# Three instead of four buffers for split weights, and two more for loads, in a hybrid decoder layer

## The diff under test

`SLOTS` goes from 4 to 3 and `RAW` from 16 to 18. A unit's halves thus wait for the unit three before it. `raw_parts`, which takes the memory of `w_hi` and `w_lo` after the split weights, has 6 buffers instead of 8; `raw`, open from the first load on, has 18 instead of 16. The sum stays 41 (and `raw_early`), and the program order of every engine is kept.

```diff
@@ -97,8 +97,8 @@
         low_counts[low_on_pool(u)] += 1
         low_count.append(low_counts[low_on_pool(u)])
 
-    SLOTS = 4
-    RAW = 16
+    SLOTS = 3
+    RAW = 18
     LATE_RAW = 3
     MORE_RAW = 2 * DC * S // D
     LAST_RAW = 6
```

## The program it belongs to

```python
proj = jnp.einsum('bsd,dn->bsn', x, w_in[l])
fq, fk, fv, ff, mq, mk, mv, lx, lg = jnp.split(proj, IN_SPLITS, axis=-1)
log_f = jax.nn.log_sigmoid((ff + b_fgate[l]).astype(jnp.float32))
y_fox = fox_attention(heads(fq, N_FOX), heads(fk, N_FOX), heads(fv, N_FOX), log_f)
y_moba = moba_attention(heads(mq, N_MOBA), heads(mk, N_MOBA), heads(mv, N_MOBA))
h_lru = rglru_branch(lx, conv_w[l], conv_b[l], w_rgate[l], b_rgate[l],
                     w_igate[l], b_igate[l], lru_lambda[l])
y_lru = jax.nn.gelu(lg) * h_lru
y = jnp.concatenate([y_fox, y_moba, y_lru], axis=-1)
y = headwise_rmsnorm(y, out_norm_g[l])
mix = jnp.einsum('bsm,md->bsd', y, w_out[l])
x = layer_norm(ALPHA * x + mix, ln1_g[l], ln1_b[l])
hid = jax.nn.silu(jnp.einsum('bsd,df->bsf', x, w_ffn_gate[l])) * jnp.einsum('bsd,df->bsf', x, w_ffn_up[l])
ffn = jnp.einsum('bsf,fd->bsd', hid, w_ffn_down[l])
x = layer_norm(ALPHA * x + ffn, ln2_g[l], ln2_b[l])
```

## Where the time went without the edit

| what | value |
|---|---|
| time, median of 3 runs | 227.74 us (227.48 to 228.03) |
| profiled execution, time | 228.63 us |
| its span, slowest core (7) | 226.9 us |
| spans of all cores | 220.8 to 226.9 us |
| PE busy | 211.5 us (93%) |
| DVE / ACT / POOL busy | 83.3 / 62.7 / 26.4 us |
| chain that ended last | PE 66%, DMA 16%, DVE 10% |
| mean DMA rate | 242 GB/s, 55.02 MB |

### Profiler output for the unedited kernel

One profiled execution on the slowest core, in us unless ns is written; L12 is line 12 of the kernel. 1 busy time (PEld: TensorE's weight loads), 2 busy tenths in 40 slices (PEclk: granted clock), 3 DMA queues, 4 the chain that ended last, 5 costly groups with the idle time before them and its releaser, 6 DMA issues.

```text
span 226.9 us, 2883 instructions; the slowest of 8 cores (220.8 to 226.9 us)
## 1 busy us (share of the span) xinstructions
PE 211.5 (93%) x1150; PEld 148.9 (66%) x1150; DVE 83.3 (37%) x170; ACT 62.7 (28%) x111; POOL 26.4 (12%) x39
## 2 busy tenths in 40 slices
PE   6499999999999996999999999999999999999970
PEld 6278337789988784988999675876546364554310
DVE  1574049847474779432221324401100101010125
ACT  4541147656962523153020212300000000000120
POOL 7200037300000033335030000000000000000000
PEclk9969888898889999699899999998888888888897
DMA  7999999999600000079982199999999999999931
GB/s 194 288 318 336 337 323 342 318 305 326 253 1 0 0 3 0 0 149 307 331 325 92 25 293 321 323 334 332 314 353 342 314 328 325 352 333 333 357 122 46
DMA packets 16349, 55.02 MB, mean 242 GB/s; under 512 B 2000, under 2 KB 2256, under 8 KB 16336
## 3 DMA queue, kind: packets, MB, share of 16 engines
q1 hardware_dynamic: 16336, 54.84, 74.5%
HBM read 54.57 MB, written 0.26 MB: 242 GB/s over the span
## 4 chain that ended last, share of the span: by engine, by line
PE 66%; DMA 16%; DVE 10%; SPq 4%; issue 1%; ACT 1%; DVEq 0%
PE psum L1255 18%; PE psum L1084 9%; DMA raw<-in_w_k 9%; DMA raw<-in_w_dn 8%; PE psum L1070 5%; PE psum L1069 5%; PE psum L1071 5%; SPq L447 4%; PE psum L1129 3%; PE psum L1020 3%; PE psum L1021 3%; PE psum L1022 3%; PE psum L1030 2%; DVE xc L779 2%; PE psum L1101 2%; PE psum L1154 2%
## 5 line engine op out<-in xcount | busy, mean ns | idle before, releaser
L1020 PE MATMUL psum<-x_hi,w_hi 128*128 128x512 f32 x56 | 23.7, 422 | 0.4 <-DVE w_lo L388 0.4
L1069 PE MATMUL psum<-w_hi,x_hi 128*128 128x390 f32 (+1 forms) x64 | 23.3, 364 | 0.0
L1255 PE MATMUL psum<-raw,x_t 128*64 128x256 f32 x168 | 22.7, 429 | 0.0
L1022 PE MATMUL psum<-x_hi,w_lo 128*128 128x512 f32 x56 | 22.7, 405 | 0.0
L1021 PE MATMUL psum<-x_lo,w_hi 128*128 128x512 f32 x56 | 22.7, 405 | 0.0
L1070 PE MATMUL psum<-w_lo,x_hi 128*128 128x390 f32 (+1 forms) x64 | 22.3, 349 | 0.0
L1071 PE MATMUL psum<-w_hi,x_lo 128*128 128x390 f32 (+1 forms) x64 | 22.3, 349 | 0.0
L716 ACT ACTIVATE silu<-psum 128x256 f32<-128x256 f32 (+1 forms) x6 | 2.2, 366 | 67.2 <-PE psum L1264 67.2
L388 POOL TENSOR_TENSOR w_lo<-raw,w_hi 128x780 fp32r<-128x780 f32 (+1 forms) x8 | 15.3, 1923 | 40.5 <-ACT w_hi L550 40.5
L1255 PEld LDWEIGHTS psum<-raw,x_t 128*64 128x64 f32 x168 | 14.1, 153 | 7.7 <-issue 1.1
L550 ACT ACTIVATE w_hi<-raw 128x1024 fp32r<-128x1024 f32 (+2 forms) x16 | 15.1, 946 | 9.7 <-DMA raw<-in_w_k 5.8
(11 more groups left out here) (179 smaller groups left out, 315.5 us busy)
## 6 DMA issues: line engine op xcount, KB each, us to landing
raw<-in_w_gu SPq DMA_DIRECT2D x21, 512.0 KB, 16.1
raw<-in_w_qg SPq DMA_DIRECT2D x8, 512.0 KB, 15.1
raw<-in_w_o SPq DMA_DIRECT2D x8, 512.0 KB, 18.0
raw_more<-in_w_gu SPq DMA_DIRECT2D x8, 512.0 KB, 13.7
raw_more<-in_w_dn SPq DMA_DIRECT2D x8, 512.0 KB, 15.5
raw<-in_w_dn SPq DMA_DIRECT2D x8, 512.0 KB, 19.0
raw<-in_w_k SPq DMA_DIRECT2D x6, 512.0 KB, 16.0
raw_late<-in_w_gu SPq DMA_DIRECT2D x6, 512.0 KB, 15.2
```

Source lines behind the costliest of these rows:

```text
L1020: nc.tensor.matmul(dst, part(w_hi, w)[:, at], x_hi[:, c, :], start=c == 0, stop=False)
L1022: last = nc.tensor.matmul(dst, part(w_lo, w)[:, at], x_hi[:, c, :], start=False, stop=c == DC - 1)
L1069: nc.tensor.matmul(dst, x_hi[:, c, rows], part(w_hi, w)[:, at], start=c == 0, stop=False)
L1255: last = nc.tensor.matmul(psum[rows_of(h), B_GU + t % 2, side * FB:(side + 1) * FB], x1_t[:, c, :], tile[:, at:at + FB], start=c == 0, sto ...
```

## On the chip

Slower: a run takes 2.4% more time than it did.

The kernel takes 233.38 us (median of 4 runs, 232.98 to 233.57) where the kernel before takes 227.88 us on the same chip: ratio 1.0241, 95% interval 1.0214 to 1.0268, or 5.5 us more. The profiled execution took 233.57 us, with a span of 231.9 us on its slowest core (4) and 227.1 to 231.9 us on all.

The account below looks back on a forecast made before the run. The prediction took TensorE as the bound, busy 211.5 of 226.9 us. 227.7 + 6.6 of waits - 1.2 from earlier loads gave 233.1 us, lowered to 232.2 us for clock and overlap; range 229.6 to 234.0.

Parts of the forecast that it names:

- deduction for the clock: From the 233.1 us sum to 232.2 us: idle TensorE time may return as higher granted clock, and small stalls may partly overlap.
- The wait at the gates: Second pair of gate matmuls: fourth value unit's copy waits, then table load and sigmoid; TensorE stalls 2.8 us.
- The crowding before the second score: Square root, value halves and keys of pair 1 crowd together on ScalarE and VectorE: about 0.7 us, an estimate.
- The turned probabilities: ScalarE step at 77.16, on the chain, starts some 1.75 us later because the last key unit's copy waits.
- the mean squares: In front of the mean squares at 97.08, the same pattern makes TensorE wait about 1.3 us.
- The gain of the earlier loads: Last stage: two 0.5 MB loads leave earlier, cutting 3.2 us off the last stream; 1.2 us gained from real TensorE waiting.
- The way to the other side: Stalls before 120 us shrink to 1.5 us, earlier loads give full 3.0 us: 226.2 us; faster by over 0.2%, chance 0.06.

## Afterwards

### Why the prediction was right, and where its terms were off

The forecast was 232.2 us, slower, with a sum of 233.1 us before a deduction for the clock; 233.38 us was measured.

**The main cause is the order of ScalarE's work.** With three pairs of halves the copy that rounds a weight unit waits for a matmul later in TensorE's order than before, and everything behind that copy waits with it. This is shown by moving copies alone, on a second chip, at the same three pairs and 18 buffers: with one copy moved behind two sigmoids the ratio to the kernel before fell from 1.0241 to 1.0055, with all moved (and one residual half on VectorE) to 0.9872. The same moves with four pairs gave 1.0004. With three pairs, the old order and no more buffers for loads it was 1.0411. That copies would wait, and in which places, is what the forecast said, for all of them but one (below).

**The wait at the gates** was forecast as 2.8 us, from a copy, a table load and a sigmoid. On cores at full clock the stretch from the first gate matmul to the first score (a product of queries and keys) grew by 3.2 us (12.0 to 15.3 us), and moving the one copy took back 3.0. The mechanism and nearly the size were right. Missing was what TensorE's clock did after the wait: on six of eight cores it fell to half for some microseconds, which made that stretch 1.6 to 2.9 us longer still.

**The crowding before the second score** was given 0.7 us and measured 2.6 us. This term was mis-sized: it left out the copy of K 1, which stands ahead of the table load, exponentials and tangents of the decay. In the kernel before (core 7) it waited for nothing:

```profile
48.98 1.05 ACT L550 ACTIVATE w_hi<-raw 128x1024 fp32r<-128x1024 f32 x1
```

After, on core 4, it waited 4.75 us, the longest of the seven such waits, for the last matmul of the value unit three before it, and started at 57.09 us. Counted from the first score that is 0.3 us after it, and before it was 3.5 us ahead of it. What stands behind that copy moved with it, down to the value halves, which at full clock start 13.5 us after the first score, where they started 9.7 us after it before. Of these 3.8 us TensorE lost 2.6; the other 1.2 us were absorbed. The chain of waits of the kernel after runs from this copy through the table load at 58.16 us to the second score. No run moved this copy alone; with all copies moved the stretch was back at 18.9 us.

**The turned probabilities** (1.75 us forecast) cost 1.3 us, and **the mean squares** (1.3 us forecast) 1.6 us. Both came where they were said to be, each behind a copy that waits.

So the waiting was 8.6 us at full clock, where the forecast had 6.6. That the sum still came out is luck: two terms that it did not size, of opposite sign, left nearly the forecast amount. The slowest core of the kernel before was not at full clock. Its granted clock was 0.81 from 52 to 66 us and again for some us near 40 and 113 us, and 0.50 from 91 to 94 us, and from the gates to the last value unit it took 87.4 us, where a core at full clock took 83.2. That loss of 4.3 us did not recur after the change, while the fall at the gates added 2.9: 8.6 + 2.9 - 4.3 = 7.2 us, as measured (94.7 - 87.4). The slowest core after also began its gates 1.2 us earlier, so its last stage started 6.0 us later. The deduction of 0.9 us supposed that idle time of TensorE comes back as a higher clock. The mean clock was in fact higher after (0.962 on the slowest core, 0.892 before), but no run ties this to the idle time: on the second chip the kernel with four pairs and the moved copies, which has none of these waits, ran at a mean clock of 0.959 to 0.981. At the gates the clock fell after the idle time.

**The gain of the earlier loads**, 1.2 us forecast, is net 1.0 us from slowest core to slowest core and 1.9 us by the median. The first chip alone cannot separate this from the clock of the last stage, which was 0.81 to 0.88 before and 1.00 on six of eight cores after. On the second chip, with all copies moved, the same exchange of buffers took 1.9 us off the last stage by the median (93.5 to 91.6 us) where the clock was 1.00 on all eight cores with four pairs and on six with three, and 3.1 us off the time (230.13 to 226.99 us), with wide intervals. The two more buffers for loads by themselves, with three pairs and the old order, are worth 3.9 us from the ratios, with wide intervals too. So the term was too small. Its reason, that TensorE has only 1.2 us of real waiting in the last stage, was read from a core with a granted clock of 0.82 to 0.85. After the change TensorE was busy for all of the 20 us from 200 to 220 us on the two cores at 0.81, and for 14.4 to 15.6 us on the six at 1.00, with the last two DN transfers on the chain. The forecast also left out that three pairs leave six buffers, not eight, to the last stage: with three pairs and 16 buffers that stage took 94.4 us, with four pairs and 16 buffers 93.5 us on the same chip. That this 0.9 us is the missing buffers and not the earlier waits was not separated.

**The way to the other side** (stalls absorbed to 1.5 us, the full 3.0 us gained) did not come: the loads took 1.0 to 1.9 us off the last stage, and the stalls were not absorbed.

### What to carry to other kernels

When a ring of buffers gets shorter, list for each engine that works in program order which instruction waits for the freed buffer, what stands behind it, and who needs that; the data may have time to spare where the queue has none. Here the shorter ring, with its memory given to earlier loads, cost 2.4% in the old order, and with the copies put behind the urgent steps the kernel was 1.3% faster than before (interval 0.6 to 1.9%). Compare cores at the same granted clock before adding up waits: the slowest core's clock can hide some of them.

### What the runs showed of the hardware

**A wait of 3 us, and one of 1.9 us, can halve the clock.** Windows of the kernel after, core 4: start and end, length, then busy time and instructions of PE, PEld, DVE, ACT and POOL, granted clock, DMA share, GB/s.

```profile
44.00:46.00 2.00, 0.83 (x5) 0.50 (x3) 0.69 (x1) 1.06 (x2) 0.15 (x1) 1.00 0.99 335
46.00:48.00 2.00, 0.17 (x1) 0.17 (x2) 0.00 (x0) 1.99 (x3) 1.68 (x1) 0.76 1.01 264
48.00:49.00 1.00, 1.00 (x2) 0.48 (x3) 0.00 (x0) 0.35 (x1) 0.00 (x0) 0.50 0.85 241
...
52.00:53.00 1.00, 1.00 (x4) 1.00 (x4) 0.63 (x1) 0.34 (x1) 0.00 (x0) 0.50 1.03 348
```

TensorE stood idle for 3.0 us up to 47.83; the granted clock fell from 1.00 to 0.50, that is from 2.4 to 1.2 GHz, and stayed there until 53 to 54 us although TensorE was busy again. The second pair of gate matmuls took 3.78 us, and 1.72 before. On core 0 the same wait left the clock at 1.00, and the stretch from the first gate matmul to the first score was 2.9 us shorter than on core 4 (15.3 against 18.2 us); core 5 had no long gate matmul either. The Trainium skill, "TensorE: Matmul & The Clock Gate", section "What's actually happening", gives 1.2 GHz as the state of an idle engine and says that activity releases the throttle; by that, the trace agrees, 0.50 after the idle time and 1.00 after some work.

The kernel before shows it too. There TensorE waits 1.9 us for VectorE up to the fourth score; core 0, where that wait ends at 88.73 us, columns as above:

```profile
89.00:90.00 1.00, 1.00 (x8) 0.91 (x8) 1.00 (x2) 0.00 (x0) 0.00 (x0) 1.00 0.00 0
90.00:91.00 1.00, 1.00 (x5) 0.86 (x4) 0.00 (x0) 0.00 (x0) 0.00 (x0) 0.50 0.00 0
```

The clock stayed at 0.50 to about 97 us, and core 0 lost 3.2 us against core 1, which had the same wait and kept 1.00. Over the six profiled executions this wait was 1.81 to 1.88 us on 24 cores, of which eight lost 1.6 to 3.2 us in this way, and 1.41 to 1.42 us on the other 24 (three pairs, K and VF copies in the old order), of which none did.

**A third level, and it did not decide the end.** Windows of the kernel after, core 4 and then core 6, columns as above.

```profile
181.00:196.00 15.00, 14.62 (x114) 7.85 (x112) 1.35 (x3) 0.77 (x2) 0.00 (x0) 1.00 1.00 319
```

```profile
181.00:196.00 15.00, 15.00 (x94) 7.54 (x92) 1.81 (x3) 0.38 (x1) 0.00 (x0) 0.81 1.01 342
```

Core 6 has a granted clock of 0.81 while core 4, on the same die, has 1.00, and their last stages take 91.3 and 91.9 us: the faster one spends the difference waiting for weights. The page "TensorE: Matmul & The Clock Gate" of the Trainium skill, section "Seeing it yourself", tells of a limit that takes a whole die to 13/16 of full clock, 81.2%. The level agrees with the 0.81 here; that the whole die shares it does not, and the measurement decides.
